# Moving the softmax division of a latent attention from the probabilities to the output of a pair of items

### What does this kernel compute?

```python
p = softmax(where(mask, q k^T * scale, -inf))         # 128 query rows at a time, causal
a = p @ v                                             # 8 heads, 64 wide each -> 512 columns
on = (o - mean) * rsqrt(var + EPS)                    # retention: group norm, per row and head of 128
r = (on * gn_g + gn_b) * silu(g)                      # 512 columns
y = concat([a, r]) @ w_out
x = layer_norm(ALPHA * x + gt1 * y)
```

### What does the change do?

Three things, as the diff shows. (1) The probabilities are no longer divided. PE transposes PB as the exponential left it (L1324 is gone). Instead DVE takes, once a pair, the two reciprocals in one instruction and copies them, each spread over 64 columns, into the pair's place in AOT (128x128, SBUF to SBUF). PE transposes that tile ("iv(p)", in front of AV(p)) into columns 128 to 255 of the other pair's PSUM bank; ACT copies it back to the place in AOT; DVE's evacuation of AV(p) becomes a product of PSUM and that tile. (2) The 32 instructions of the retention's norm move from the heads of group 0 into the items: one behind each exponential of n = 8 to 23, two behind each of 24 to 31. POOL's two jobs change places: `pool_x0` first, then `pool_finish_retention`. (3) The split of the first piece of `w_out` is done in halves of 128x1024: ACT at n = 20 and 24, DVE at n = 26 and 28.

```diff
-        def act_norm_retention(t):
-            for h in range(4):
-                o, k = RO[:, t, 128 * h:128 * h + 128], 4 * t + h
-                ins = act.activation(o, o, ACT.Identity, scale=rsr[:, k:k + 1], bias=nbr[:, k:k + 1])
-            ins.then_inc(ro_n.up(), 1)
+        def act_norm_retention(k):
+            t, h = divmod(k, 4)
+            o = RO[:, t, 128 * h:128 * h + 128]
+            A.wait_ge(*rs_nb[1])
+            act.activation(o, o, ACT.Identity, scale=rsr[:, k:k + 1], bias=nbr[:, k:k + 1]).then_inc(ro_n.up(), 1)
...
-                G.wait_ge(*ro_n[t + 1])
+                G.wait_ge(*ro_n[4 * t + 4])
...
-                    if g == 0:
-                        A.wait_ge(*rs_nb[1])
-                        act_norm_retention(t)
...
             if g == 0:
+                pool_x0()
                 pool_finish_retention(m_rot[8])
-                pool_x0()
...
+            def pair_sums(p):
+                k = 8 * (p % 4)
+                return sm[:, k + 2:k + 7:4], sm[:, k + 3:k + 8:4]
+            def pair_bank(p):
+                return PS[:, 6 + p % 2, 0:128], PS[:, 7 - p % 2, 128:256]
+            def pair_home(p):
+                h, i = ITEMS[2 * p]
+                return AOT[:, 2 * g + h // 2, 128 * i:128 * i + 128]
...  pe_att, T(k)
-                        P.wait_ge(*pn_ok[k + 1])
+                        P.wait_ge(*p_ok[k + 1])
...  pe_pair
+                P.wait_ge(*ri_ok[p + 1])
+                P.wait_ge(*(o_ev[p] if p else bank[7]))
+                tr(pair_bank(p)[1], pair_home(p)).then_inc(iv_pe.up(), 1)
+                P.wait_ge(*(iv_ok[p] if p else bank[6]))
                 P.wait_ge(*pt0_ok[2 * p + 2])
                 P.wait_ge(*pt1_ok[long_before(2 * p + 2)])
-                if p >= 2:
-                    P.wait_ge(*o_ev[p - 1])
...  act_att
-                        A.wait_ge(*ri_ok[k + 1])
-                        act.activation(PB[k % 2][:, 0:nk], PB[k % 2][:, 0:nk], ACT.Copy,
-                                       scale=smq(k)[3]).then_inc(pn_ok.up(), 1)
...
+                    if n >= 4 and n % 2 == 0:
+                        p = n // 2 - 2
+                        A.wait_ge(*iv_pe[p + 1])
+                        act.copy(pair_home(p), pair_bank(p)[1]).then_inc(iv_ok.up(), 1)
...  behind the exponential
-                    if g == 1 and n == 12:
-                        act_wo_begin()
+                    if g == 0 and 8 <= n < NI:
+                        for k in ((n - 8,) if n < 24 else (2 * n - 32, 2 * n - 31)):
+                            act_norm_retention(k)
+                    if g == 1 and n in (20, 24):
+                        act_wo_begin(n // 4 - 5)
...  dve_att
-                    if 1 <= n <= NI:
-                        _, _, rs, ri = smq(n - 1)
-                        V.wait_ge(*p_ok[n])
-                        dve.reciprocal(ri, rs).then_inc(ri_ok.up(), 1)
...  behind the maximum and the copy of T
+                    if n >= 3 and n % 2:
+                        p = n // 2 - 1
+                        V.wait_ge(*p_ok[2 * p + 2])
+                        rs, ri = pair_sums(p)
+                        dve.reciprocal(ri, rs).then_inc(vs.up(), 1)
+                        V.wait_ge(*vs.last)
+                        dve.tensor_copy(pair_home(p).rearrange("p (z n) -> p z n", z=2),
+                                        ri.unsqueeze(2).to_broadcast([128, 2, 64])).then_inc(ri_ok.up(), 1)
                     if n >= 4 and n % 2 == 0:
                         p = n // 2 - 2
                         V.wait_ge(*o_pe[p + 1])
-                        dve.tensor_copy(AOT[...], PS[:, 6 + p % 2, 0:128]).then_inc(o_ev.up(), 1)
+                        V.wait_ge(*iv_ok[p + 1])
+                        dve.tensor_tensor(pair_home(p), pair_home(p), pair_bank(p)[0], ALU.mult).then_inc(o_ev.up(), 1)
-                    if g == 1 and n == 14:
-                        dve_wo_begin()
+                    if g == 1 and n in (26, 28):
+                        dve_wo_begin(n // 2 - 13)
                     if g == 0 and 4 <= n < 20 and n % 2 == 0:
                         dve_x_again(n // 2 - 2)
```

More of the change, by code:

```diff
@@ L1147, in sp_wo_begin, with act_wo_begin, dve_wo_begin @@
                 sp.dma_start(*piece(OWR, X["w_out"][0], range(8), i)).then_inc(wo_w[i].up(), 16)
-        def act_wo_begin():
+        def act_wo_begin(i):
+            at = slice(1024 * i, 1024 * i + 1024)
             A.wait_ge(*wo_w[0][1])
-            act.copy(OWH[:, 0:2048], OWR[:, 0:2048]).then_inc(wo_whi.up(), 1)
-        def dve_wo_begin():
+            act.copy(OWH[:, at], OWR[:, at]).then_inc((wo_whi if i else as_).up(), 1)
+        def dve_wo_begin(i):
+            at = slice(1024 * i, 1024 * i + 1024)
             V.wait_ge(*wo_whi[1])
-            dve.tensor_tensor(OWRL, OWR[:, 0:2048], OWH[:, 0:2048].bitcast(F32), ALU.subtract).then_inc(wo_wok.up(), 1)
+            dve.tensor_tensor(OWRL[:, at], OWR[:, at], OWH[:, at].bitcast(F32), ALU.subtract).then_inc(
+                (wo_wok if i else vs).up(), 1)
         sp_wo_begin()
@@ L1255, in program @@
             if g == 0:
+                pool_x0()
                 pool_finish_retention(m_rot[8])
-                pool_x0()
             close(m_q, m_k, m_tq, m_tk)
             bank[2], bank[3] = m_qt.last, m_kt.last
-            s_pe, t0_pe, t1_pe, o_pe = (by_pe(n) for n in ("s_pe", "t0_pe", "t1_pe", "o_pe"))
-            p_ok, pn_ok, pt0_ok = by_act("p_ok"), by_act("pn_ok"), by_act("pt0_ok")
+            s_pe, t0_pe, t1_pe, o_pe, iv_pe = (by_pe(n) for n in ("s_pe", "t0_pe", "t1_pe", "o_pe", "iv_pe"))
+            p_ok, pt0_ok, iv_ok = by_act("p_ok"), by_act("pt0_ok"), by_act("iv_ok")
             bias_ok, ri_ok, pt1_ok, o_ev = by_dve("bias_ok"), by_dve("ri_ok"), by_dve("pt1_ok"), by_dve("o_ev")
@@ L1318, in act_att @@
                 A.wait_ge(*m_tk[8])
-                for n in range(NI + 2):
-                    if 1 <= n <= NI:
-                        k = n - 1
-                        nk = 128 * (ITEMS[k][1] + 1)
-                        A.wait_ge(*ri_ok[k + 1])
-                        act.activation(PB[k % 2][:, 0:nk], PB[k % 2][:, 0:nk], ACT.Copy,
-                                       scale=smq(k)[3]).then_inc(pn_ok.up(), 1)
-                    if n >= 2:
+                for n in range(NI + 3):
+                    if 2 <= n <= NI + 1:
                         k = n - 2
@@ L1369, in dve_att @@
                         dve.tensor_copy(PTB[k % 3][:, 512:512 + w_], PS[:, 5, 0:w_]).then_inc(pt1_ok.up(), 1)
+                    if n >= 3 and n % 2:
[6 more added lines that the diff above has]
+                                        ri.unsqueeze(2).to_broadcast([128, 2, 64])).then_inc(ri_ok.up(), 1)
                     if n >= 4 and n % 2 == 0:
                         p = n // 2 - 2
-                        h, i = ITEMS[2 * p]
                         V.wait_ge(*o_pe[p + 1])
-                        dve.tensor_copy(AOT[:, 2 * g + h // 2, 128 * i:128 * i + 128], PS[:, 6 + p % 2, 0:128]).then_inc(
-                            o_ev.up(), 1)
-                    if g == 1 and n == 14:
-                        dve_wo_begin()
+                        V.wait_ge(*iv_ok[p + 1])
+                        dve.tensor_tensor(pair_home(p), pair_home(p), pair_bank(p)[0], ALU.mult).then_inc(o_ev.up(), 1)
+                    if g == 1 and n in (26, 28):
+                        dve_wo_begin(n // 2 - 13)
                     if g == 0 and 4 <= n < 20 and n % 2 == 0:
@@ L1385, in program @@
             bank[4], bank[5], bank[6], bank[7] = pt0_ok[NI], pt1_ok.last, o_ev[NP - 1], o_ev[NP]
-            close(m_rot, m_kt, m_va, m_qt, s_pe, t0_pe, t1_pe, bias_ok, pt1_ok, pt0_ok, p_ok, pn_ok, ri_ok)
+            close(m_rot, m_kt, m_va, m_qt, s_pe, t0_pe, t1_pe, bias_ok, pt1_ok, pt0_ok, p_ok, ri_ok, iv_pe, iv_ok)
             if g == 0:
```

### What does the profiler show before the change?

The page is one execution under the profiler, slowest core; times in us unless marked ns, Lnnn a source line. Parts: engine busy times, 40 slices in busy tenths (PEclk is TensorE's granted clock), DMA queues, the critical chain, the costliest instruction groups (busy, mean ns, idle before and its releaser), DMA issues.

```text
span 2760.1 us, 33359 instructions
## 1 busy us (share of the span) xinstructions
PE 2645.4 (96%) x13338; PEld 2115.9 (77%) x13338; DVE 1850.2 (67%) x2413; ACT 1341.5 (49%) x1917; POOL 351.8 (13%) x222
## 2 busy tenths in 40 slices
PE   7999899998999999999999999999999799999998
PEld 3577666776888888876888877878888688887877
DVE  5777565578776778795444247443344899999998
ACT  3541777434222333444452356344433577777775
POOL 1000460000000000000000000000000266333332
PEclk9999999999999999999999999999999899999999
DMA  9311210023443956623001130210024899999996
GB/s 329 123 62 47 104 47 1 20 103 120 154 151 136 343 209 241 232 94 135 3 31 46 46 123 1 92 61 1 1 72 166 331 367 392 386 383 382 381 375 250
DMA packets 149362, 451.25 MB, mean 163 GB/s; under 512 B 16762, under 2 KB 50840, under 8 KB 124624
## 3 DMA queue, kind: packets, MB, share of 16 engines
q1 hardware_dynamic: 132944, 419.33, 40.9%
q0 software_dynamic: 16256, 29.71, 3.0%
HBM read 411.21 MB, written 62.93 MB: 172 GB/s over the span
## 4 chain that ended last, share of the span: by engine, by line
PE 69%; DMA 12%; DVE 11%; ACT 6%; issue 2%; SPq 0%; POOL 0%; POOLq 0%; DVEq 0%; ACTq 0%
PE PS L181 64%; PE PS L192 5%; DMA MR<-in_w_e_up 4%; DMA MR<-in_w_e_gate 3%; DMA MR<-in_w_e_down 3%; DVE ML L4121 3%; ACT MH L4116 1%; PE PS L643 1%; DVE BIG L503 0%; ACT BIG L1104 0%; DVE ST L509 0%; DVE WOP L1999 0%; DMA BIG<-in_w_ada 0%; DVE XR L4250 0%; DMA BC<-in_w_ada 0%
## 5 line engine op out<-in xcount | busy, mean ns | idle before, releaser
L4121 DVE TENSOR_TENSOR ML<-MR,MH 128x2048 fp32r<-128x2048 f32 x144 | 329.5, 2300 | 29.3 <-ACT MH L4116 28.8
L181 PE MATMUL PS<-MH,MX 128*128 128x512 f32 x1024 | 323.2, 397 | 11.8 <-DVE ML L4121 9.2
L4116 ACT CAST MH<-MR 128x2048 fp32r<-128x2048 f32 x144 | 275.3, 1914 | 91.1 <-DMA MR<-in_w_e_up 42.1
L181 PE MATMUL PS<-BIG 128*64 128x128 f32 (+12 forms) x1616 | 244.0, 349 | 15.9 <-DVE BIG L4443 5.0
L181 PEld LDWEIGHTS PS<-MH,MX 128*128 128x128 f32 x1024 | 190.4, 190 | 57.2 <-DVE ML L4121 16.8
L181 PEld LDWEIGHTS PS<-BIG 128*64 128x64 f32 (+5 forms) x1616 | 144.6, 164 | 77.2 <-issue 51.5
L181 PE MATMUL PS<-ML,MX 128*128 128x512 f32 x512 | 200.9, 392 | 0.0
L181 PE MATMUL PS<-WOP,T4R 128*128 128x512 f32 x672 | 155.0, 389 | 1.4 <-DVE WOP L2266 1.4
L181 PE MATMUL PS<-T1R,T2R 128*128 128x512 f32 x672 | 154.6, 389 | 0.0
L192 PE MATMUL PS<-CT,BIG 128*128 128x128 f32 (+3 forms) x1016 | 137.3, 274 | 15.9 <-ACT BIG L1332 5.8
L192 PEld LDWEIGHTS PS<-CT,BIG 128*128 128x128 f32 (+3 forms) x1016 | 116.0, 138 | 46.3 <-issue 14.7
(11 more groups left out here) (641 smaller groups left out, 6037.9 us busy)
## 6 DMA issues: line engine op xcount, KB each, us to landing
MR<-in_w_e_gate SPq DMA_DIRECT2D x50, 1024.0 KB, 19.3
MR<-in_w_e_up SPq DMA_DIRECT2D x48, 1024.0 KB, 20.0
MR<-in_w_e_down SPq DMA_DIRECT2D x46, 1024.0 KB, 19.3
BIG<-in_w_ff SPq DMA_DIRECT2D x32, 1024.0 KB, 7.2
BIG<-fz SPq DMA_DIRECT2D x28, 1024.0 KB, 4.9
fz<-BIG SPq DMA_DIRECT2D x48, 512.0 KB, 2.7
XR<-in_w_e_down SPq DMA_DIRECT2D x18, 1024.0 KB, 18.6
BC<-in_w_ada SPq DMA_DIRECT2D x32, 512.0 KB, 3.5
```

The costliest lines, as they stand in the source:

```text
L181: ins = pe.matmul(o, l, r, start=(start and n == 0), stop=(stop and n == len(pairs) - 1), skip_group_check=True)
L4116: act.copy(cut_at(MH, i), raw(i)).then_inc(e.w_hi.up(), 1)
L4121: dve.tensor_tensor(cut_at(ML, i), raw(i), cut_at(MH, i).bitcast(F32), ALU.subtract).then_inc(e.w_lo.up(), 1)
```

### What were the times without the change?

| | us |
|---|---|
| median of 3 runs (2758.01 to 2762.12) | 2759.64 |
| profiled execution | 2762.15 |
| its span, first to last instruction | 2760.1 |
| heads of group 0, attention of group 0 | from about 292 to 320, from 320 to 402 |
| heads of group 1, attention of group 1 | from about 402 to 429, from 429 to 510 |

### What happened to the run time?

The kernel needs nearly the same time, 0.35% more.

The changed kernel took 2770.89 us (median of 6 runs, 2768.34 to 2774.18); the kernel before, run beside it, 2761.03 (median of 5). The ratio is 1.0035, with an interval of 1.0025 to 1.0045: slower, by 9.9 us between the medians. One further run of the kernel before took 4933.76 us, and one each of experiments 6 and 8 took 7954.74 and 6600.71; these three slow executions are left out of the medians and ratios. The profiled executions took 2768.34 and 2762.15. The forecast was 2772, slower.

What follows compares the result with a forecast made beforehand. PE was taken to bound both groups' heads and the long items. Group 0's +12.2 and group 1's 0.0, added to the median of 2759.64, gave 2772 us, with a range of 2756 to 2779.

Steps and rivals of the forecast that it cites:

- the tail: End of each group: the last AV waits for DVE's reciprocal and copy and PE's added transpose, +0.55 us per group.
- group 1: Group 1's attention: added transposes +2.7, tail +0.55, PE idle time taken back -3.3, together 0.0 us.
- the first scores: Group 0, first scores to the first dve_x_again: the sum had no term for this stretch.
- heads of group 0: End of group 0's heads: with the norms moved out, first scores start earlier, -0.6 us.
- lock step: Group 0, n = 4 to 18: DVE and POOL run in step, 5.5 us a pair instead of 4.11, +9.7 us.
- behind n = 18, up to the tail: Group 0 after n = 18: spread copies wait for POOL, +0.4 and +1.0; seven further pairs' transposes, +1.2 us.
- the copy waits like `dve_x_again`: Group 0: the spread copy is held off until POOL's instruction ends, ending at 2.55 us instead of taking 0.22.
- copy runs free: Rival, group 0: POOL holds off only dve_x_again; 32.6 us against 29.6, total +4.1, 2764 us; chance 0.20.
- the 3.3 counted: Short items of group 1: PE idle time taken back, 3.3 us, between 2.5 and 5.0.
- the same as now within 1.5: Sign: group 1's attention keeps its present length within 1.5 us.
- POOL's order costs nothing: Rival, group 0: PE alone sets the pace; about 2759 us, chance 0.13; its best end 2753, chance 0.07.
- the one of the tables: Rival, ACT: 24 items load tables twice, 1.28 us each, up to 61 us, some 2800 us; chance 0.02.

Runs made afterwards that it cites:

- experiment 6: Changed kernel with dve_x_again on ACT, spread by one reciprocal, last pair's spread ahead of the transposes' copy, norms two an item from n = 16; 2759.05 us.
- experiment 8: Changed kernel with the first w_out piece split whole again (ACT at n = 12, DVE at n = 14); 2773.34 us, ratio 1.0043.
- Experiments 1: Kernel before with only POOL's two jobs swapped, input first and retention behind it; 2766.34 us, ratio 1.0011.
- experiment 4: Changed kernel with each POOL instruction on the input cut into two of 128x512; 2762.44 us, ratio 1.0002.
- experiment 9: As experiment 6, but with the spread by a reduction in group 0 and by the copy in group 1; 2753.90 us, ratio 0.9977.
- 10: As experiment 9, but with the spread copy in both groups; 2762.96 us, ratio 1.0007.
- experiment 11: Changed kernel with the last pair's spread moved ahead and group 0's spread by a reduction, dve_x_again still on DVE; 2758.64 us, ratio 0.9992.
- experiment 3: Changed kernel with the spread made by a two-input maximum in place of the copy; 2770.65 us, ratio 1.0034.
- experiment 2: Changed kernel with the norms back in the heads and POOL's old order, leaving the division and the split's halves; 2763.13 us, ratio 1.0004.
- experiment 7: Changed kernel with the last pair's reciprocal and copy ahead of the copy of the last transposes in each group; 2768.20 us, ratio 1.0024.
- 5: Changed kernel with the spread made by one reciprocal of the sums, each read 64 times; 2767.99 us, ratio 1.0022.

### Why was the prediction right?

It was right in direction, time (2772 against 2771) and main mechanism. Two terms were mis-sized, the tail and group 1, with opposite signs, and one was missing, the first scores. That the time came within 1 us is in part luck: of the +12.2 the changed stretches show +8.6 and the medians 9.9, and the 2759.64 that it was added to came out as 2761.03 beside the changed kernel. By its own steps, in us of the profiled executions:

| step | predicted | measured |
|---|---|---|
| heads of group 0 | -0.6 | -0.6 |
| first scores to the first `dve_x_again` | 0 | -1.7 |
| lock step, first to last `dve_x_again` | +9.7 | +9.2 |
| behind n = 18, up to the tail | +2.6 | +2.0 |
| tail of group 0 | +0.55 | +1.3, and +1.6 by the clock |
| group 1 | 0.0 | -3.1 |
| sum | +12.2 | +8.6 |

*The lock step.* Most signs came as listed: one L842 of 0.81, then seven longer ones (1.15 to 1.68, three of them under the 1.3 that it named), each ending 0.55 us behind POOL; the copies' mean 1.14 us against 0.23; rounds of 5.41 where I had 5.5 (from 323.44 to 362.20 it is 38.8 us, I had 39.3). The measured round is POOL's alone: two instructions, 0.08 between them, and 0.63 in which `dve_x_again` has its turn. Experiments 1, 4, 9, 10 and 11 show its cause by taking it apart. Its choice, that the copy waits like `dve_x_again`, held. Its reason, the copy's speed, isn't shown to be the cause: experiment 3's maximum takes 292 ns alone and is held off, experiment 9's reduction takes 286 and isn't. The rule of the lock that the prediction cites from the Trainium skill, page "SBUF — State Buffer", section "SBUF: two separate sides", agrees: 1138 ns for the copy beside POOL, 227 without. The rival "copy runs free" described what a free copy would do, and experiment 11, where the spread is free, gave its 32.6 us from first to last L842 (325.93 to 356.67 + 1.88); by other steps, though: it had counted intervals of 3.0, 4.2 and 5.4, and they were 2.5 to 5.8 with a last L842 of 1.88.

*The heads* gained 0.64, from the copy that no longer stands behind norms (28.03 again in experiment 2, which puts the norms back).

*The first scores* were not in the sum. The stretch up to the first `dve_x_again` took 6.70 us before and 5.01 after, because PE ran it at another clock: granted 0.56 before (PE had waited 1.49 us just ahead), 1.00 after (0.87 us). The stretch of the kernel before (columns as in the earlier trace rows), then of the one after:

```profile
320.46:327.16 6.70, 6.61 (x29) 5.66 (x30) 2.36 (x11) 3.98 (x16) 6.46 (x6) 0.56 0.01 4
```

```profile
318.43:323.44 5.01, 4.44 (x30) 3.55 (x31) 2.09 (x8) 2.89 (x14) 0.00 (x0) 1.00 0.01 3
```

The pause alone doesn't settle it: behind the same 0.87 us the clock over the first 6.70 us was 0.53 in experiment 6, 0.75 in 7, 9 and 10, and 1.00 in 3, 4, 5, 8 and 11. What does stays open, and the 1.7 us may not come again in another execution.

*The tail* of group 0 was mis-sized. AV(15) came 1.38 us behind the copy of the transposes, not 0.10 and 0.55: I counted DVE's and PE's steps but not that POOL, whose last three instructions wait for the last of the moved norms, is at work there. Its L1118 holds the copy of 407.19, shown in experiment 7, to its end:

```profile
406.80 1.26 POOL L1118 TENSOR_TENSOR BIG<-BIG 128x512 f32<-128x512 f32 x1
```

Then came the lower clock. In group 1, without POOL, it was 0.65 (copy's end 514.55, AV(15) 515.20): the predicted +0.55.

*Group 1* was mis-sized, too. One transpose per pair costs 0.11 us of PE, not 0.17: a pair of i = 5 took 5.98 us before and 6.09 after, as these starts of the same three transposes' rows show, before and then after:

```profile
475.23 0.82 PE L192 MATMUL PS<-CT,BIG 128*128 128x128 f32 x6
...
481.21 0.82 PE L192 MATMUL PS<-CT,BIG 128*128 128x128 f32 x6
```

```profile
481.41 0.82 PE L192 MATMUL PS<-CT,BIG 128*128 128x128 f32 x6
...
487.50 0.82 PE L192 MATMUL PS<-CT,BIG 128*128 128x128 f32 x6
```

That is 1.0 of the 3.1. Some 0.6 more is the clock at the group's start, 0.51 in the kernel before and 0.75 in the changed one: at 1.00 in both, experiments 1 and 4 have 81.95 and 79.36, so 2.6. The rest, 1.5, is idle time of PE that came back beyond the 3.3 counted, most of all beside the split (experiment 8). With it the sign "the same as now within 1.5" failed.

*The rivals.* The one by which POOL's order costs nothing fell with the +9.2 us of the lock step; the one of the tables, since ACT loads no table during group 0's attention after the change.

Between the medians the loss is 9.9 us, between the profiled executions 6.2; the table's 8.6 lies between. The other 2.4 of the profiled difference fell outside the changed stretches (1.4 ahead of the heads, the rest behind).

### What carries over to other kernels?

Ahead of moving work on POOL, list DVE's instructions beside it and their operands: beside POOL's two-input instructions, one that reads two streams from SBUF, or copies or scales from SBUF to SBUF, waited here for the end of the POOL instruction in flight, so it is the length of POOL's single instruction, not its load, that sets the price. Where POOL in turn waits for such a DVE instruction, the two fall into step and PE follows them. The cure costs little: a DVE form that is not held off (here the reduction), an operand in PSUM, another engine, or shorter POOL instructions. And ahead of reading a difference of 1 us out of two profiles, compare the granted clock at the start of the stretch.

### What did the runs show of the hardware?

- A reciprocal of 128x128 takes 0.94 us, a reduction over an axis of one with the same result shape 0.29, a copy 0.23; the first two aren't lengthened beside POOL's 2.35 us instructions, the copy (up to 2.43) and the two-input maximum (up to 2.23) are.
- The holding off works both ways: POOL's 1.27 us instructions became 1.59 to 1.73 us where a DVE instruction had come first (experiment 4), its 2.35 us ones up to 2.81 (experiment 11).
- Over the first 6.70 us of group 0's items the granted clock lay between 0.53 and 1.00 in kernels with the same heads and the same pause of 0.87 us ahead (experiments 6 and 11); at 0.56 before the change and 1.00 after it, PE came to the first L842 in 6.70 and 5.01 us. A pause of 1.85 us was followed by a granted clock of 0.65 (changed kernel), one of 2.02 by 1.00 (experiment 4).
